# Transposed conditioning weights summed per column, later fills, and the recurrent squares on GpSimd, in a hybrid decoder layer

**Profile.** How to read it: one execution, slowest core, us unless ns; L and a number is a source line. 1 busy time by engine, 2 the same in 40 slices (tenths; PEclk the granted TensorE clock), 3 DMA queues, 4 the chain that set the end, 5 groups by cost and what they waited for, 6 DMA issues and landing times.

```text
span 502.9 us, 10453 instructions; the slowest of 8 cores (499.2 to 502.9 us)
## 1 busy us (share of the span) xinstructions
PE 387.4 (77%) x3596; PEld 198.7 (40%) x3596; DVE 370.9 (74%) x513; ACT 354.6 (71%) x558; POOL 59.0 (12%) x76
## 2 busy tenths in 40 slices
PE   0024689959858995989979768778978888997994
PEld 0024334424323442334434323445555665543441
DVE  1586748486686878898889855689688897577776
ACT  3110578977978987586877797987778998755552
POOL 1022000000000010000000000024244544500000
PEclk9999999969979999799999999766789999998999
DMA  8999955050020256022180004400460000466796
GB/s 231 335 324 210 210 100 153 0 167 2 1 83 2 72 104 119 1 84 52 34 206 5 2 0 177 160 2 3 75 96 3 3 5 1 128 207 209 284 299 214
DMA packets 15779, 54.86 MB, mean 109 GB/s; under 512 B 1648, under 2 KB 3824, under 8 KB 14064
## 3 DMA queue, kind: packets, MB, share of 16 engines
q1 hardware_dynamic: 12960, 45.81, 29.1%
q0 software_dynamic: 2768, 8.39, 10.1%
HBM read 52.10 MB, written 10.49 MB: 124 GB/s over the span
## 4 chain that ended last, share of the span: by engine, by line
PE 32%; ACT 21%; DVE 19%; issue 13%; DMA 11%; SPq 1%; POOL 1%; DVEq 1%; ACTq 0%; POOLq 0%
DMA big<-x 11%; PE ps L700 9%; PE ps L536 6%; PE ps L517 4%; ACT big L900 4%; PE ps L657 3%; DVE big L1203 3%; PE ps L531 3%; DVE big L1109 3%; PE ps L628 2%; ACT L784 2%; DVE big L1139 2%; ACT big L720 2%; ACT big L784 1%; DVE big L1141 1%
## 5 line engine op out<-in xcount | busy, mean ns | idle before, releaser
L536 PE MATMUL ps<-big 128*128 128x512 bf16 x384 | 92.6, 392 | 8.8 <-DVE big L1141 8.8
L900 ACT ACTIVATE big<-ps 128x1024 bf16<-128x1024 f32 x76 | 75.0, 1028 | 10.1 <-PE ps L628 9.9
L1203 DVE TENSOR_TENSOR big<-big 128x1024 bf16<-128x1024 bf16 x76 | 63.2, 867 | 16.6 <-ACT big L900 16.4
L517 PE MATMUL ps<-big 128*128 128x512 bf16 x256 | 64.7, 408 | 8.1 <-ACT big L734 4.3
L657 PE MATMUL ps<-big 128*64 128x128 bf16 (+2 forms) x1136 | 59.1, 245 | 12.2 <-DVE big L1203 9.8
L700 PE MATMUL ps<-big 128*128 128x512 bf16 x256 | 57.6, 387 | 3.5 <-DVE big L1260 3.5
L536 PEld LDWEIGHTS ps<-big 128*128 128x128 bf16 x384 | 37.5, 100 | 55.2 <-issue 17.4
L628 PE MATMUL ps<-big 64*128 64x32 bf16 (+1 forms) x984 | 45.5, 225 | 7.8 <-ACT big L900 5.9
L517 PEld LDWEIGHTS ps<-big 128*128 128x128 bf16 x256 | 25.0, 103 | 52.6 <-issue 30.1
L628 PEld LDWEIGHTS ps<-big 64*128 64x128 bf16 x984 | 33.0, 137 | 30.7 <-issue 30.7
L493 PE MATMUL ps<-big 128*128 128x128 bf16 x128 | 11.9, 269 | 39.8 <-DVE big L1005 38.0
(11 more groups left out here) (120 smaller groups left out, 636.8 us busy)
## 6 DMA issues: line engine op xcount, KB each, us to landing
big<-x SPq DMA_DIRECT2D x32, 512.0 KB, 6.0
big<-w_ada SPq DMA_DIRECT2D x8, 1024.0 KB, 18.9
out<-big SPq DMA_DIRECT2D x15, 512.0 KB, 3.1
big<-w_att POOLq DMA_DIRECT2D x4, 1024.0 KB, 14.2
big<-w_ada SPq DMA_DIRECT2D x8, 512.0 KB, 4.7
big<-vscr SPq DMA_DIRECT2D x2, 2048.0 KB, 9.8
big<-w_lru POOLq DMA_DIRECT2D x8, 256.0 KB, 29.2
vscr<-big SPq DMA_DIRECT2D x1, 2048.0 KB, 13.4
```

What stands on the lines that cost most here:

```text
L517: ins = pe.matmul(o, lhsT=WX[g][:, cj, kc, :], rhs=hT[:, kc, tc * 512:(tc + 1) * 512], start=(kc == 0), stop=(kc == 7))
L536: ins = pe.matmul(o, lhsT=hT[:, kc, i * 128:(i + 1) * 128], rhs=W_[:, kc, :], start=(kc == 0), stop=(kc == 7))
L900: act.activation(out=Pt[pt], in_=view(ps[:, sb_ * 512:sb_ * 512 + 1], [[512, 2], [1, 512]]), func=AF.Exp, scale=0.125).then_inc(sem("a_e"), 1)
L1203: dve.tensor_tensor(out=pv, in0=pv, in1=mview, op=ALU.mult).then_inc(sem("v_p"), 1)
```

**Starting point.**

| | before |
|---|---|
| time, median of 3 runs | 505.07 us (503.06 to 505.88) |
| time of the profiled execution | 504.4 us |
| its span, slowest core | 502.9 us (cores 499.2 to 502.9) |
| TensorE busy | 387.4 us (77%) |
| DVE busy | 370.9 us (74%) |
| ScalarE busy | 354.6 us (71%) |
| GpSimd busy | 59.0 us (12%) |
| loaded, mean rate | 54.86 MB moved, 109 GB/s |

**Reference program.**

```python
mod = silu(c) @ w_ada + b_ada                      # (1024) @ (1024, 3072)
shift, scale, gate = split(mod, 3)
h = rms_norm(x, norm_pre) * (1 + scale) + shift
xa, ga, q, k, v, gb = split(h @ w_in)              # six parts of 512 columns
xa = causal_depthwise_conv(xa, conv_w, conv_b)     # width 4
ya = rms_norm(rg_lru(xa, ...) * silu(ga), norm_rec)
yb = dilated_attention(rotary(q), rotary(k), v)    # (128,1), (512,4), (2048,16), mixed by denominators
yb = rms_norm(yb * silu(gb), norm_att)
x = x + gate * rms_norm(concat([ya, yb]) @ w_out, norm_post)
```

**Patch.**

`w_ada` is given transposed: 16 tiles of 128 output columns x 1024 inputs, scale and shift in turn. silu(c) is spread over all partitions (two matmuls against ones, then one activation), and each tile needs one DVE product whose sum goes to one column; that column is finished at once. ScalarE alone modulates the first quarter, block by block, and the first projection waits block by block. x is loaded ahead of the conditioning tiles, the weights in another order, and x of the later quarters waits for the q weights. Slot 0 has no fills; the others hold up to five. The block-diagonal gate weights are packed to half size. The squares of the recurrent outputs go from ScalarE to GpSimd. The angle work for the rotation goes ahead of the sums, the masks and the cosine copy behind the first convolution.

```diff
-FILL = [[("q", 2 * s), ("v", 2 * s), ("q", 2 * s + 1), ("v", 2 * s + 1)] for s in range(6)]
-FILL += [[("v", 12), ("q", 12), ("v", 13), ("v", 14)], [("v", 15), ("q", 13), ("q", 14), ("q", 15)]]
-FILL += [[("k", 0), ("k", 1), ("k", 2)]]
-FILL += [[("k", 3 + 3 * s), ("g", 2 * s), ("k", 4 + 3 * s), ("g", 2 * s + 1), ("k", 5 + 3 * s)] for s in range(4)]
-FILL += [[("k", 15), ("g", 8), ("g", 9)]]
-FILL += [[("g", 10 + 3 * s), ("g", 11 + 3 * s), ("g", 12 + 3 * s)] for s in range(2)]
+SM_CARRY, SM_ONE, SM_SSP, SM_STDP, SM_RSTDP, SM_POSF, SM_SP, SM_HB, SM_LNH, SM_B1, SM_RAW = 84, 88, 96, 112, 128, 144, 160, 164, 172, 173, 181
+
+
+
+FILL = [[], [("q", 0), ("q", 1), ("q", 2), ("q", 3)], [("v", 0), ("v", 1)], [("v", 2), ("v", 3), ("q", 4), ("v", 4)]]
+FILL += [[("q", 5), ("v", 5), ("q", 6), ("v", 6)], [("q", 7), ("v", 7), ("q", 8), ("v", 8), ("q", 9)]]
+FILL += [[("v", 9), ("q", 10), ("v", 10), ("q", 11)], [("v", 11), ("v", 12), ("q", 12), ("v", 13)]]
+FILL += [[("v", 14), ("v", 15), ("q", 13), ("q", 14), ("q", 15)], [("k", 0), ("k", 1), ("k", 2)]]
+FILL += [[("k", 3), ("g", 0), ("k", 4), ("g", 1), ("k", 5)], [("k", 6), ("g", 2), ("k", 7), ("g", 3), ("k", 8)]]
+FILL += [[("k", 9), ("g", 4), ("k", 10), ("g", 5), ("k", 11)], [("k", 12), ("g", 6), ("k", 13), ("g", 7), ("k", 14)]]
+FILL += [[("k", 15), ("g", 8), ("g", 9), ("g", 10), ("g", 11)], [("g", 12), ("g", 13), ("g", 14), ("g", 15)]]
 NS = 16
 QK = [f for slot in FILL for f in slot if f[0] in "qk"]
 QKI = {f: i for i, f in enumerate(QK)}
-XN_SLOT = {0: 1, 2: 2, 4: 3}
-XT_SLOT = {1: 1, 3: 2, 5: 3}
+XN_SLOT = {2: 1, 4: 2, 6: 3}
+XT_SLOT = {3: 1, 5: 2, 7: 3}
 GN_SLOT = 12
-GATE_PART = {6: (0, 1), 7: (2,), 9: (3, 4), 10: (5, 6), 11: (7,)}
+GATE_PART = {7: (0, 1), 8: (2,), 9: (3, 4, 5), 10: (6,), 11: (7,)}
...
-        o_wada = [o_QT, o_QT + 2048, o_V, o_V + 2048, o_LT, o_LT + 2048, o_LT + 4096, o_KT + 2048]
-        wada_sl = [f32v(o, 2048) for o in o_wada]
-        acc = f32v(o_R, 2048)
+        wadaT = [f32v(o + i * D, D) for o, n in ((o_LT, 6), (o_KT + 2048, 2), (o_QT, 4), (o_V, 4)) for i in range(n)]
+        SCR = f32v(o_R, D)
+        c_row = f32v(o_R + D, D, 0, 1)
...
-            def ld_ada(kc):
-                sp.dma_start(out=wada_sl[kc], in_=wada_d[kc * 128:(kc + 1) * 128, 0:2 * D]).then_inc(sem("ld_wada%d" % kc), 16)
+            def ld_ada(n):
+                sp.dma_start(out=wadaT[n], in_=wadaT_d[n * 128:(n + 1) * 128, :]).then_inc(sem("ld_wada%d" % n), 16)
             def ld_x(blk):
                 if blk >= 4:
                     sp.wait_ge(sem("v_xn"), blk - 3)
                 sp.dma_start(out=xs[blk % 4], in_=x_d[blk * 128:(blk + 1) * 128, :]).then_inc(sem("ld_x%d" % (blk % 4)), 16)
-            ld_ada(0)
-            sp.dma_start(out=posi, in_=pos_d).then_inc(sem("ld_pos"), 16)
-            ld_x(0)
+            for t in range(4):
+                ld_x(t)
+            for n in range(16):
+                ld_ada(n)
+            sp.dma_start(out=wbd.rearrange("p g m -> p (g m)"), in_=wbd_d).then_inc(sem("ld_wbd"), 16)
             sp.dma_start(out=mask32, in_=mask_d).then_inc(sem("ld_mask"), 16)
-            for t in range(1, 4):
-                ld_ada(t)
-                ld_x(t)
-            for t in range(4, 8):
-                ld_ada(t)
-            sp.dma_start(out=wbd.rearrange("p g m -> p (g m)"), in_=wbd_d).then_inc(sem("ld_wbd"), 16)
+            sp.wait_ge(sem("ld_wq"), 16)
             for t in range(4, NB):
...
-            pool.wait_ge(sem("ld_wada4"), 16)
+            pool.wait_ge(sem("ld_wada10"), 16)
             load_x(0, 0)
             load_x(1, 0)
-            pool.wait_ge(sem("ld_wada6"), 16)
+            pool.wait_ge(sem("ld_wada13"), 16)
+            load_x(0, 1)
+            load_x(1, 1)
+            load_w("q")
+            load_x(0, 2)
+            load_x(1, 2)
             load_w("v")
-            load_w("q")
-            for cj in range(1, 4):
-                load_x(0, cj)
-                load_x(1, cj)
-
-            pool.wait_ge(sem("v_acc"), 8)
+            load_x(0, 3)
+            load_x(1, 3)
+
+            pool.wait_ge(sem("v_acc"), 16)
             for cj in range(4):
...
+            def lru_square(s):
+                tc, cj = s // 4, s % 4
+                y = yT[:, cj, tc * 512:(tc + 1) * 512]
+                pool.wait_ge(sem("v_y"), s + 1)
+                if tc >= 1:
+                    pool.wait_ge(sem("t_ss"), tc)
+                pool.tensor_tensor(out=SQ[cj], in0=y, in1=y, op=ALU.mult).then_inc(sem("p_sq"), 1)
+
             for s in range(NS):
-                if s == 7:
+                if s == 8:
                     pool.wait_ge(sem("t_v"), NB)
                     load_w("k")
-                if s == 8:
+                if s == 9:
                     pool.wait_ge(sem("t_qk"), QKI["q", 15] + 1)
                     load_w("g")
+                if s >= 3:
+                    lru_square(s - 3)
                 tail(s)
             for pair in range(16):
                 ch, j = pair // 4, pair % 4
+                if pair in (0, 2, 3):
+
+                    lru_square(NS - 3 + (0, None, 1, 2)[pair])
...
-            def ada_columns():
-                pe.wait_ge(sem("v_acc"), 8)
+            def spread_c():
+                pe.wait_ge(sem("ld_crow"), 16)
                 pe.wait_ge(sem("p_const"), 3)
-                for i in range(16):
-                    ins = pe.matmul(bank(5, i, i + 1), lhsT=acc[:, i * 128:(i + 1) * 128], rhs=ones32[:, 0:1], start=True, stop=True)
-                ins.then_inc(sem("t_modc"), 1)
+                for h in range(2):
+                    ins = pe.matmul(bank(2 + h), lhsT=ones32[0:1, :], rhs=c_row[:, h * 512:(h + 1) * 512], start=True, stop=True)
+                ins.then_inc(sem("t_crow"), 1)
             def modulated(tc):
-                pe.wait_ge(sem("a_hT"), 4 * tc + 4)
-                pe.wait_ge(sem("v_hT"), 4 * tc + 4)
+                pe.wait_ge(sem("a_hT"), 4 * tc + 8)
+                if tc >= 1:
+                    pe.wait_ge(sem("v_hT"), 4 * tc)
             def in_proj(g, s):
                 tc, cj = s // 4, s % 4
                 if s < 4:
                     pe.wait_ge(sem("ld_p%s%d" % ("xg"[g], cj)), 16)
-                if cj == 0:
+                if cj == 0 and tc >= 1:
                     modulated(tc)
                 o = turn(PROJI[s, g])
                 for kc in range(8):
+                    if s == 0 and g == 0:
+                        pe.wait_ge(sem("a_hT"), kc + 1)
                     ins = pe.matmul(o, lhsT=WX[g][:, cj, kc, :], rhs=hT[:, kc, tc * 512:(tc + 1) * 512], start=(kc == 0), stop=(kc == 7))
...
             def lru_ss(tc, b):
-                pe.wait_ge(sem("a_sq"), 4 * tc + 4)
+                pe.wait_ge(sem("p_sq"), 4 * tc + 4)
                 if b == 0:
...
+            spread_c()
             pe.wait_ge(sem("v_const"), 1)
             for p in range(4):
                 x_transpose(0, p)
-            ada_columns()
-            pe.wait_ge(sem("ld_wbd"), 16)
             for s in range(NS):
+                if s == 1:
+                    pe.wait_ge(sem("ld_wbd"), 16)
                 if s >= 1:
                     gates(s - 1)
                 if s < NS:
                     in_proj(0, s)
                     in_proj(1, s)
-                    for p in range(2):
+                    for p in range(min(2, len(FILL[s]))):
                         if s in XT_SLOT:
...
+            act.wait_ge(sem("t_crow"), 1)
+            act.activation(out=SCR, in_=ps[:, 1024:2048], func=AF.Silu).then_inc(sem("a_scr"), 1)
+            act.wait_ge(sem("v_ang"), 9)
+            act.activation(out=SN, in_=ANG, func=AF.Sin).then_inc(sem("a_sin"), 1)
             act.activation(out=smc(SM_SP, 4), in_=ppc(PP_LAM, 4), func=AF.Exp, scale=-1.0).then_inc(sem("a_sp"), 1)
...
             x_square(0, range(4))
             x_rstd(0)
-            act.wait_ge(sem("v_ang"), 9)
-            act.activation(out=SN, in_=ANG, func=AF.Sin).then_inc(sem("a_sin"), 1)
-            act.wait_ge(sem("v_g1"), 3)
-            hT_even(0, (0, 2))
+            for kc in range(8):
+                p, kk = kc // 2, kc % 2
+                act.wait_ge(sem("t_xT"), p + 1)
+                act.wait_ge(sem("v_mod"), 2 * kc + 2)
+                act.activation(out=hT[:, kc, 0:512], in_=bank16(tr_bank(("x", 0, p)))[:, kk * 512:(kk + 1) * 512],
+                               func=AF.Identity, scale=smc(SM_G1 + kc), bias=smc(SM_SHIFT + kc)).then_inc(sem("a_hT"), 1)
             act.wait_ge(sem("v_ang"), 14)
             act.wait_ge(sem("v_trig"), 2)
             act.activation(out=SN, in_=ANG, func=AF.Sin).then_inc(sem("a_sin"), 1)
@@ -800,13 +830,6 @@
                 act.wait_ge(sem("a_ln"), 2 * s + 1)
                 act.activation(out=B, in_=B, func=AF.Exp, scale=0.5, bias=smc(SM_LNH)).then_inc(sem("a_ln"), 1)
-            def lru_square(s):
-                tc, cj = s // 4, s % 4
-                act.wait_ge(sem("v_y"), s + 1)
-                if tc >= 1:
```

(125 more changed lines are left out.)

**Forecast.** Transfers were taken to set the pace until about 70 us, then ScalarE to bound the projections. The terms were summed as 505 - 8 - 3 + 1 = 493 (as written), rounded to 494 us, range 485 to 503.

**After the run.** Slower: a run takes 2.4% more time than it did.

| | before | after |
|---|---|---|
| time, median | 504.93 us (503.06 to 505.88) | 517.02 us (514.93 to 518.06, and one at 536.84) |
| ratio, after to before | | 1.0238 [1.0191, 1.0285] |
| profiled execution | 504.4 us | 518.06 us |
| its span, slowest core | 502.9 us | 516.4 us |
| first matmul of the projection | 55.90 us | 42.28 us |

The kernel is 2.4% slower, 12 us. It starts the projections 13.6 us earlier and reaches attention 11.1 us later; attention takes 2.3 us more. Attention in the kernel before begins at 311.2 us, not near 282. One run of the changed kernel (536.84 us) and one of the kernel with only the squares moved, further down (526.50 us), fell in a slower state of the chip and are left out of the ratios.

A forecast was written before the change was run, and what follows sets the result against it.

The forecast's parts named there:

- -8 for an earlier head: Head before the first projection: sixteen shorter sums and block-by-block modulation start projections about 10 us earlier, 8 us kept.
- -3 for squares off ScalarE: Recurrent outputs: sixteen squares of 0.62 us each, 10 us in all, leave ScalarE, partly hidden, saving 3 us.
- +1 for uneven fills: Projection slots: unevenly redistributed fills cost perhaps 1 us.
- the first projection would start near 45 us: Head: ScalarE modulates each column block as it comes, so the first projection starts 10 us earlier than 55.9 us.
- I keep 8 us: After the head: x's second quarter still arrives near 66 us, but two projection pairs with gates run ahead of it.
- GpSimd is idle there: Recurrent outputs' squares: GpSimd has room for them, having taken 1.65 us for a product of this size.
- The way to a slower kernel that was named beforehand: Slots: late weights hold early slots until 70 us, later ones carry five fills, GpSimd slows DVE; about 507 us, chance 0.07.

**Why the prediction was wrong.**

494 us, a gain of 11, was forecast, as -8 for an earlier head, -3 for squares off ScalarE and +1 for uneven fills. (505 - 8 - 3 + 1 is 495; the 493 written there is a slip and changes nothing.) Measured were 517.02 us, a ratio of 1.0238 [1.0191, 1.0285]. All three terms missed.

**The main cause is the new distribution of the work over the slots.** With the old fills, x slots, gate parts and load order put back, and the rest of the change kept, the kernel took 509.99 us, ratio 1.0098 [1.0069, 1.0128]: the slots cost 1.4%, 7.0 us. With the squares on ScalarE and the new head in both, new slots against old ones are 514.01 us against 507.19, ratios 1.0189 [1.0167, 1.0211] and 1.0052 [1.0032, 1.0071], again 6.9 us. The forecast had +1 for this, taken from no row.

A slot is the stretch from one convolution on DVE to the next, and a fill is one block of q, k, v or gate projected in it. Inside the cost three places are known. First, slot 9: three parts of the gate row's sum, the recurrent norm and two rotations made DVE 18.9 us busy of 23.1, 2.5 more went into waiting for the third part's tile, and ScalarE waited 8.4 us. Spreading the gate parts alone brought the slot to 17.9 us and the time to 513.36 us (1.0172 [1.0143, 1.0201]), 3.7 us less by the medians, 3.3 by the ratios, whose intervals still touch. Second, slots 6 and 7: the last quarter of x is squared in the slot in which ScalarE also makes the recurrent norm's factor, and transposed in the slot whose second fill needs it. Preparing x one slot earlier shortened these two slots by 8.5 us with nothing taken back in slots 2 to 5, but 4.4 us less of ScalarE's work were in them then (26.1 us busy instead of 30.5), so about half of the 8.5 may be that work and not the collision. The kernel as a whole went to 521.53 us, as slot 1 lost 13.5 us, 9.6 of them with ScalarE waiting for x. Third, five fills instead of three in slots 13 and 14, and four instead of three in slot 15: slots 13 and 14 are 7.2 us longer, and TensorE is busy 15.7 of the 17.3 us of slot 14 instead of 8.7 of 12.6. No run isolates that last one. These shares do not add to the 7.0, since the same slots also receive work that the early slots are rid of.

**The head was forecast at -8 and costs about 2.6 us by itself.** That the first projection would start near 45 us, 10 us earlier, held: it started at 42.28 us instead of 55.90, and its first result was evacuated at 50.3 instead of 59.6. The step that failed is the next one, "I keep 8 us": it looked at x's arrival near 66 us and at the recurrent weights, not at the weights of the fills. With only the new head in the kernel before, TensorE waited 14.1 us for them and began the fills at 61.79 us, against 61.70 before. The transfers were saturated until 70 us in both (DMA share from 60 to 70 us 1.00, before 0.92), and hardly a byte was saved (54.61 MB moved instead of 54.86). And the idle TensorE came back at a granted clock of 0.51 (1.2 GHz) instead of 1.00 (2.4 GHz), so the first 32 matmuls took 9.30 us instead of 7.07, and the second convolution came 2.3 us later than before. This kernel took 507.19 us, 1.0052 [1.0032, 1.0071]. How the 2.3 us pass to the end is open: at the fifteenth convolution nothing of them was left on the profiled core, and at the output projection it was 2.5 us behind. The Trainium skill, "TensorE: Matmul & The Clock Gate", section "What's actually happening", says that the throttled clock is the default and that activity releases it; the trace agrees, the granted clock averaged 0.68 over the 14 idle us and was at 1.00 from 66.4 us on.

The new order of fills and loads meets just that: slot 0 has no fills, so the recurrent work can run ahead while their weights arrive. It did, by 17.1 us at the second convolution, and by 16.1 at slot 6. But that number compares slots with unequal contents. In the changed kernel the first 32 matmuls of fills start at 61.61 us, before at 61.70, and take 7.07 us in both; at their end the changed kernel is ahead by one pair of projections (16 matmuls, 3.6 us at full clock) and 8 gate matmuls (about 1.1 us), not by 17 us. Ahead of slot 6 stand 19 fills instead of 24, and x is one quarter behind. The quarter of x fell due in slots 6 and 7; the five fills did not, as slots 6 to 9 hold 16 in both kernels (82.1 us against 63.0), but in slots 13 to 15 (14 fills instead of 9). How the 19 us that slots 6 to 9 lost divide is known only as far as the two runs on the gate parts and on x go.

**The squares were forecast at -3 and cost 1.5 to 3 us.** The changed kernel took 517.02 us with them on GpSimd, 514.01 with them on ScalarE (1.0238 against 1.0189); alone, in the kernel before, 506.54 us, 1.0029 [1.0012, 1.0045]. The step that failed is "GpSimd is idle there", and with it the 3 us that ScalarE's relief was to give. The projections of the kernel before did gain a little, 1.1 us at the last convolution; in the changed kernel no gain shows. Attention lost more: 125.1 us against 121.4 in the changed kernel, 128.7 against 122.8 in the kernel before (medians of the eight cores 125.2 against 122.3, and 126.2 against 122.8). That GpSimd was idle was true of the slots and wrong for their last three squares, which run in attention, where it multiplies and squares that stage's outputs. From the timeline of the changed kernel at 361 us:

```profile
361.12 1.48 POOL L455 TENSOR_TENSOR big<-big 128x512 bf16<-128x512 bf16 x1
...
361.63 1.52 DVE L1222 TENSOR_TENSOR big<-big 128x1024 bf16<-128x1024 bf16 x1
...
362.85 1.44 PE L598 MATMUL ps<-big 128*128 128x512 bf16 x3 [1.72 <-POOL big L455]
...
363.94 0.66 DVE L1222 TENSOR_TENSOR big<-big 128x1024 bf16<-128x1024 bf16 x1
```

Two prices stand here. TensorE, in the middle of attention, waits 1.72 us for the last square, which stands in GpSimd's order behind two products of attention; on ScalarE it was done before TensorE asked. And DVE's mask product takes 1.52 us beside the square and 0.66 without it. Over all 76 of them the mean is 909 ns instead of 867 before, 3.1 us more; first after, then before:

```profile
L1222 DVE TENSOR_TENSOR big<-big 128x1024 bf16<-128x1024 bf16 x76 | 66.3, 909 | 17.6 <-ACT big L921 17.3 <-issue 0.2
```

```profile
L1203 DVE TENSOR_TENSOR big<-big 128x1024 bf16<-128x1024 bf16 x76 | 63.2, 867 | 16.6 <-ACT big L900 16.4
```

In the slots one convolution product of 48 took 1.71 us beside a square, against 0.76, while most squares met the rotation's product, which reads PSUM and took its usual 0.68 us beside one. The Trainium skill, "SBUF — State Buffer", section "SBUF: two separate sides", states that a DVE operation with two SBUF inputs and a GpSimd operation that reads SBUF exclude each other for a whole instruction. The trace agrees on both kinds of product. How the attention loss divides between the wait and the slower products was not run.

**The sum as measured**, each part added to the ones before it: the head takes the kernel to a ratio of 1.0052, the squares on top of it to 1.0098, the slots on top of both to 1.0238. By these ratios that is +2.6, +2.3 and +7.1 us, together the 12.

The way to a slower kernel that was named beforehand, at 507 us and a chance of 0.07, named mechanisms that the runs show: weights that hold the first fills, five fills in the later slots, GpSimd's products beside DVE's (in attention above all). It was 10 us short, and named neither the pile in slot 9 nor the quarter of x that moved into slots 6 and 7.

**What to carry to other kernels.**

Before an earlier start is booked as a gain, list every tensor that the following work needs and when it lands under the saturated transfers: the lead lasts up to the first of them, and an idle TensorE may come back at half its clock, as it did here after 14 us. When work is moved to later slots, judge the lead with equal work done (here 17 us by slots, under 5 us of TensorE's work by contents), and look for slots in which two rare jobs (a norm, a transpose, parts of a side sum) now meet, because their waits chain through all engines even where none is fully busy. An engine that is idle on the average is not idle in the stage where the moved work falls, and GpSimd products beside DVE products with two SBUF inputs are paid for by DVE.

**What the runs showed of the hardware.**

TensorE's granted clock was 0.51 for the 4.7 us after 14 idle us, and 1.00 in the kernel that had kept it busy: 11 matmuls of 128x512 in these 4.7 us against 23. A 128x512 bf16 square on GpSimd took 1.04 us in most slots, 1.48 us when it met DVE's products in attention, and a copy of three columns on GpSimd, 0.19 us as a rule, took 1.11 us beside a DVE product with two SBUF inputs: each engine can hold up the other.
